# Diffusion backbone, two layers: first modulation in column halves, three up-projection tiles multiplied token tile by token tile

### What is the reference?

```python
mod = (jax.nn.silu(cond) @ lp['w_ada'] + lp['b_ada'])[:, None, :]      # w_ada: 1024 x 6144
sh1, sc1, g1, sh2, sc2, g2 = jnp.split(mod, 6, axis=-1)
h = rmsnorm(x, lp['norm1']) * (1 + sc1) + sh1
proj = h @ lp['w_in']
...
x = x + g1 * y
h = rmsnorm(x, lp['norm2']) * (1 + sc2) + sh2
u = conv3(h @ lp['w_up'], lp['conv_ff'])                                # w_up: 1024 x 5632
ua, ub = jnp.split(u, 2, axis=-1)
x = x + g2 * ((jax.nn.silu(ua) * ub) @ lp['w_down'])
```

### Which lines change?

At the start of a layer the w_ada items of shift and scale are cut otherwise: an item is now 256 rows by 512 columns (loaded in rows of 2 KB), and the first eight items hold the first column half of shift and of scale, the other eight the second half. The first half is multiplied, transposed and turned into gains for tiles 0 to 3; the second half is multiplied right away in layer 1, and after item 0 of w_in in layer 0. ScalarE modulates tiles 0 to 3 before it moves the second half. In layer 0 the constants are loaded in five parts, the masks and rotary tables last, and the first three w_in items are loaded ahead of the second eight w_ada items; TensorE prepares the conditions before it transposes the tokens. In the feed-forward three up-projection items are multiplied together, tile of H by tile of H; the context part of the roots is first copied out of its PSUM bank (SQ), which the third item uses. The diff, cut to its core:

```diff
@@ -481,7 +482,7 @@
 
             if l == 0:
                 return AS0[:, x % NAS, :], as_in[x % NAS], 16 * (x // NAS + 1)
-            return (BS_D[:, x, :] if x < 2 else BS_H[:, x - 2, :] if x < 12 else BS_N[:, x - 12, :]), bs_in[x], 16
+            return (BS_H[:, x, :] if x < 10 else BS_D[:, x - 10, :] if x < 12 else BS_N[:, x - 12, :]), bs_in[x], 16
...
@@ -670,12 +671,18 @@
 
         @block.sync
         def _(sp):
-            sp.dma_start(K[:, :], consts).then_inc(const_in, 16)
+            def constant(c0, c1, landed_):
+                sp.dma_start(K[:, c0:c1], consts[:, c0:c1]).then_inc(landed_, 16)
+
+            constant(K_ID, K_ID + P, const_in)
+            sp.dma_start(CR[0:8, :], c.rearrange("a (k p) -> (a k) p", p=P)).then_inc(c_in, 16)
+            sp.dma_start(CR[8:16, :], c_ctx.rearrange("(k p) -> k p", p=P)).then_inc(c_in, 16)
             for i in range(TT):
                 src = x_sample[0, P * i:P * (i + 1), :] if i < QT else x_prompt[0, :, :]
                 sp.dma_start(XIN[:, i, :], src).then_inc(x_in[i], 16)
-            sp.dma_start(CR[0:8, :], c.rearrange("a (k p) -> (a k) p", p=P)).then_inc(c_in, 16)
-            sp.dma_start(CR[8:16, :], c_ctx.rearrange("(k p) -> k p", p=P)).then_inc(c_in, 16)
+                if i == 0:
+                    constant(K_ONE, K_ONE + P, ones_in)
+                    constant(K_MH, K_N, ones_in)
...
-                sp.dma_start(rows, ada_src(l, x)).then_inc(landed_, 16)
+                h, sc, kp = x // 8, x // 4 % 2, x % 4
+                src = w_ada[l, 2 * P * kp:2 * P * (kp + 1), D * sc + 512 * h:D * sc + 512 * (h + 1)]
+                sp.dma_start(rows.rearrange("p (k n) -> p k n", k=2),
+                             src.rearrange("(k p) n -> p k n", p=P)).then_inc(landed_, 16)
...
-                    for x in range(8 * ADA_A):
+                    for x in range(8):
...
+                    elif r == RAW - 1:
+                        for x in range(8, 16):
+                            stage_ada(0, x)
+                        constant(K_MASK, K_ONE, rest_in)
+                        constant(K_SEL, K_MH, rest_in)
...
+                    for x in (10, 11):
+                        stage_ada(l + 1, x)
+                    sp.wait_ge(w_used, l * NW + (SPL + NW - 4))
+                    for x in range(10):
+                        stage_ada(l + 1, x)
+                    sp.wait_ge(x_pre, (l + 1) * KT)
+                    for x in range(12, NBS):
...
-                for s in range(NPROJ, NPROJ + NOUT + 2):
+                for s in range(NPROJ, NPROJ + NOUT + 3):
                     item(l, s)
                 norm_root(l * 2 + 1)
                 for t in range(KT):
                     prompt_columns(l, t)
                 s0 = NPROJ + NOUT + 2
-                for s in range(s0, s0 + 4):
+                for s in range(s0 + 1, s0 + 4):
...
-            def first_move(l, sc):
-
-                act.wait_ge(aw_used, l * (8 * ADA_A) + 8 * sc + 8)
-                if sc:
-                    act.wait_ge(ada_tr, l * 3 + sc)
-                copy(R[:, :], PS[:, sc, 0:256]).then_inc(ada_ev, 1)
+            def first_move(l, h):
+
+                act.wait_ge(aw_used, l * (8 * ADA_A) + 8 * h + 8)
+                if h:
+                    act.wait_ge(ada_tr, l * 3 + h)
+                copy(R[:, :], PS[:, 7 * h, 0:256]).then_inc(ada_ev, 1)
...
-                first_move(l, 1)
                 item(l, 0)
-                act.wait_ge(mod_ok, l * 2 + 1)
                 for t in range(KT):
+                    if t == 4:
+                        first_move(l, 1)
+                    if t % 4 == 0:
+                        act.wait_ge(mod_ok, l * 3 + 1 + t // 4)
                     modulate(l * 2, 0, t)
-                    if t == 1:
-                        item(l, 1)
+                    if t in (1, 3, 5):
+                        item(l, (t + 1) // 2)
 
 
                 for ch in range(len(TOKEN_CHUNKS)):
                     mine = [s_ for s_, item_ in enumerate(TOKEN_ITEMS) if item_[0] == ch]
-                    for s_ in mine[2 if ch == 0 else 1:]:
+                    for s_ in mine[4 if ch == 0 else 1:]:
...
@@ -1098,10 +1119,12 @@
                     square(l * 2 + 1, t)
                     if t == KT - 2:
                         item(l, NPROJ + NOUT + 1)
+                        item(l, NPROJ + NOUT + 2)
+                act.wait_ge(bc_mm, l * 2 + 2)
+                copy(SQ[:, 0, 0:P], PS[:, 5, P:2 * P]).then_inc(root_copy, 1)
                 for t in range(KT):
                     modulate(l * 2 + 1, 1, t)
-                    if t == 4:
-                        item(l, NPROJ + NOUT + 2)
+                item(l, NPROJ + NOUT + 3)
                 act.wait_ge(gs_mm, l * 8 + 8)
                 copy(RG[:, :], PS[:, 7, 0:256]).then_inc(ada_ev, 1)
 
...
-                    if e != 2:
-                        item(l, s0 + {0: 3, 1: 4, 3: 5}[e])
+                    if e < 2:
+                        item(l, s0 + 4 + e)
...
+            pe.wait_ge(c_in, 32)
+            tr(PS[:, 6, 0:16], CR[:, :]).then_inc(c_tr, 1)
+
+            pe.wait_ge(c_silu, 1)
...
+            def first_products(l, x):
+
+                rows, landed_, value = staged(l, x)
+                pe.wait_ge(landed_, value)
+                h, sc, kp = x // 8, x // 4 % 2, x % 4
+                for kk in range(2):
+                    for g in range(4):
+                        ins = mm(PS[32 * g:32 * g + 32, 7 * h, P * sc:P * (sc + 1)], CT[:, 2 * kp + kk, :],
+                                 rows[:, 512 * kk + P * g:512 * kk + P * (g + 1)],
+                                 kp == 0 and kk == 0, kp == 3 and kk == 1)
+                ins.then_inc(aw_used, 1)
...
-                for x in range(8 * ADA_A):
-                    rows, landed_, value = staged(l, x)
-                    pe.wait_ge(landed_, value)
-                    ada_products(x % 8, PS[:, x // 8, 0:256], rows, x % 8 == 0, x % 8 == 7).then_inc(aw_used, 1)
-                    if l and x == 5:
+                for x in range(8):
+                    first_products(l, x)
+                    if l and x == 1:
                         pe.wait_ge(x_fin, l * KT + 6)
                         vector_rows()
-                    if x == (1 if l else 8):
+                    if x == (3 if l else 4):
                         first_sums(l * 2)
                         last_sums(l * 2)
-                    if x == (4 if l else 11):
-                        spread_roots(l * 2)
-                    if x == 12:
-                        ada_rows(l * 6, PS[:, 2, :]).then_inc(ada_tr, 1)
-                ada_rows(l * 6 + 1, PS[:, 4, :]).then_inc(ada_tr, 1)
+                spread_roots(l * 2)
+                ada_rows(l * 6, PS[:, 2, :]).then_inc(ada_tr, 1)
+
+                def late_products():
+
+                    for x in range(8, 16):
+                        first_products(l, x)
+                if l:
+                    late_products()
...
+                    if s == 0:
+                        if l == 0:
+                            late_products()
+                        pe.wait_ge(ada_ev, l * 6 + 2)
+                        rows_of(PS[:, 7, 256:512], R).then_inc(ada_tr, 1)
...
@@ -1574,7 +1617,10 @@
                     pe.wait_ge(w_lo, l * NW + (RAW + s + 2))
                     for k in range(KT):
                         pe.wait_ge(h_lo, l * (2 * KT) + (KT + k + 1))
-                        for e in range(2):
+                        for e in range(3):
+                            if e == 2 and k == 0:
+                                pe.wait_ge(w_lo, l * NW + (RAW + s + 3))
+                                pe.wait_ge(root_copy, l + 1)
                             ins = three(halves(e), wslot(l, s + e), P * k, (H_hi[:, k, :], H_lo[:, k, :]),
                                         k == 0, k == KT - 1)
                             if k == KT - 1:
...
-                for e in range(2, 4):
+                for e in range(3, 4):
...
-                for t in range(2):
-                    normalise(N, t)
+                normalise(N, 0)
 
             def normalise(N, t):
                 if t < 2:
@@ -1745,11 +1794,16 @@
                 else:
                     dve.wait_ge(hf, N * (2 * KT) + (2 * t - 2))
                 v.tensor_tensor(XN[:, t % 2, 0:NLAT], X[:, t, 0:NLAT], PS[:, 6, :], ALU.mult)
-                v.tensor_tensor(XN[:, t % 2, CTX0:CTX0 + P], X[:, t, CTX0:CTX0 + P], PS[:, 5, P:2 * P],
-                                ALU.mult).then_inc(xn, 1)
-
-            def norm_rest(N):
+                if N % 2:
+                    dve.wait_ge(root_copy, N // 2 + 1)
+                v.tensor_tensor(XN[:, t % 2, CTX0:CTX0 + P], X[:, t, CTX0:CTX0 + P],
+                                SQ[:, 0, 0:P] if N % 2 else PS[:, 5, P:2 * P], ALU.mult).then_inc(xn, 1)
+
+            def norm_rest(N, middle=None):
+                normalise(N, 1)
                 for t in range(KT):
```

(63 more changed lines are left out.)

### What did one profiled run look like?

One profiled execution on the slowest core, in us unless ns is written; L12 is line 12 of the kernel. 1 busy time (PEld: TensorE's weight loads), 2 busy tenths in 40 slices (PEclk: granted clock), 3 DMA queues, 4 the chain that ended last, 5 costly groups with the idle time before them and its releaser, 6 DMA issues.

```text
span 1744.1 us, 29770 instructions
## 1 busy us (share of the span) xinstructions
PE 1668.3 (96%) x11742; PEld 1507.7 (86%) x11742; DVE 996.5 (57%) x1604; ACT 590.2 (34%) x1085; POOL 553.2 (32%) x313
## 2 busy tenths in 40 slices
PE   6999988999999999999989999899999999999998
PEld 4888555798999999999968965568899999999997
DVE  4275455237766666666832844541476666666675
ACT  3423444425222222222352234452342222222224
POOL 1354010233433333443325510112333333333332
PEclk8999999999999999999999999999999999999999
DMA  8322520231222222222722344004122222222221
GB/s 325 105 76 79 182 76 1 87 120 49 84 74 72 72 72 72 72 73 73 268 54 80 97 127 149 24 13 157 49 62 79 77 72 72 72 73 79 77 73 61
DMA packets 148449, 156.17 MB, mean 90 GB/s; under 512 B 8280, under 2 KB 118404, under 8 KB 148356
## 3 DMA queue, kind: packets, MB, share of 16 engines
q1 hardware_dynamic: 148356, 154.87, 28.2%
HBM read 151.54 MB, written 3.31 MB: 89 GB/s over the span
## 4 chain that ended last, share of the span: by engine, by line
PE 84%; ACT 5%; DVE 5%; issue 2%; POOL 2%; DMA 1%; SPq 1%; ACTq 0%; DVEq 0%; POOLq 0%
PE PS L1182 79%; PE PS L1186 4%; ACT HF L947 1%; ACT PT L919 1%; POOL SS L887 1%; DMA AS<-in_w_ada_dram 1%; DVE H_lo L1754 1%; ACT PR L1055 1%; ACT H_hi L919 1%; POOL W_lo L859 1%; ACT W_hi L919 0%; DVE CF L2019 0%; DVE X L1780 0%; DVE XN L1747 0%; DVE CF L2022 0%
## 5 line engine op out<-in xcount | busy, mean ns | idle before, releaser
L859 POOL TENSOR_TENSOR W_lo<-RW,W_hi 128x1024 fp32r<-128x1024 f32 (+1 forms) x184 | 482.7, 2632 | 886.2 <-ACT W_hi L919 886.2
L1182 PE MATMUL PS<-H_hi,W_hi 128*128 128x384 f32 x1856 | 576.1, 310 | 10.8 <-DVE H_lo L1754 6.5
L1182 PE MATMUL PS<-H_hi,W_lo 128*128 128x384 f32 x1856 | 576.5, 311 | 0.0
L1182 PE MATMUL PS<-H_lo,W_hi 128*128 128x384 f32 x1856 | 576.0, 310 | 0.0
L1182 PEld LDWEIGHTS PS<-H_hi,W_hi 128*128 128x128 f32 x1856 | 351.7, 190 | 13.4 <-issue 9.5
L1182 PEld LDWEIGHTS PS<-H_hi,W_lo 128*128 128x128 f32 x1856 | 350.4, 189 | 0.0
L1182 PEld LDWEIGHTS PS<-H_lo,W_hi 128*128 128x128 f32 x1856 | 350.3, 189 | 0.1
L919 ACT ACTIVATE W_hi<-RW 128x1024 fp32r<-128x1024 f32 (+1 forms) x184 | 191.3, 1047 | 102.5 <-PE PS L1182 102.5
L1182 PE MATMUL PS<-G_hi,W_hi 128*128 128x384 f32 x704 | 218.8, 311 | 2.2 <-DVE G_lo L2032 2.2
L1182 PE MATMUL PS<-G_lo,W_hi 128*128 128x384 f32 x704 | 218.1, 310 | 0.0
L1182 PE MATMUL PS<-G_hi,W_lo 128*128 128x384 f32 x704 | 217.9, 309 | 0.0
(11 more groups left out here) (196 smaller groups left out, 1886.5 us busy)
## 6 DMA issues: line engine op xcount, KB each, us to landing
RW<-in_w_up_dram SPq DMA_DIRECT2D x88, 512.0 KB, 3.7
RW<-in_w_ada_dram SPq DMA_DIRECT2D x48, 512.0 KB, 4.0
RW<-in_w_down_dram SPq DMA_DIRECT2D x44, 512.0 KB, 3.6
RW<-in_w_in_dram SPq DMA_DIRECT2D x28, 512.0 KB, 3.7
AS<-in_w_ada_dram SPq DMA_DIRECT2D x16, 512.0 KB, 11.7
GS<-in_w_ada_dram SPq DMA_DIRECT2D x14, 512.0 KB, 6.9
BS_H<-in_w_ada_dram SPq DMA_DIRECT2D x10, 512.0 KB, 10.1
RW<-in_w_out_dram SPq DMA_DIRECT2D x32, 128.0 KB, 2.8
```

Source lines behind the costliest of these rows:

```text
L859: nc.gpsimd.tensor_tensor(W_lo[:, slot, 0:width], RW[:, raw, 0:width], W_hi[:, slot, 0:width].bitcast(F32), ALU.subtract).then_inc(w_lo, 1)
L1182: return nc.tensor.matmul(out, lhsT, rhs, start=start, stop=stop, skip_group_check=True)
```

### How long did it take before?

| what | value |
|---|---|
| median of 3 runs | 1748.97 us (1747.81 to 1749.28) |
| the profiled execution, its own time | 1746.09 us |
| its span in the profile | 1744.1 us |
| TensorE matmuls busy | 1668.3 us (96%), 11742 instructions |
| weight loads / VectorE / ScalarE / GpSimd busy | 1507.7 / 996.5 / 590.2 / 553.2 us |
| mean granted TensorE clock | 0.989 |
| first product of W_in with H | 40.4 us |
| TensorE waiting for H_lo | 13.9 us in 8 waits, the longest 3.7 us |
| one W_hi copy (ScalarE), mean | 1047 ns |
| one W_lo subtraction (GpSimd), mean | 2632 ns |

### Faster or slower?

The edit hardly moved the run time (-0.39%).

The changed kernel takes 1740.93 us, median of 7 runs (1739.41 to 1744.40); the kernel before, on the same chip, 1748.97 us (1746.68 to 1749.64). The ratio is 0.9961, 95% interval 0.9950 to 0.9972: 8.0 us faster by the medians, half of what was forecast. The ratio puts the gain at 6.8 us (4.9 to 8.7).

What follows compares the result with a forecast made beforehand. TensorE was taken to bound the kernel nearly everywhere except at the starts of the stages changed. From 1749 us, 11 (layer 0), 4 (layer 1) and 1 (feed-forward) were subtracted: 1733 us, range 1726 to 1741.

Steps and rivals of the forecast that it cites:

- the start of layer 1: Start of layer 1: half of 64 small matmuls, about 4 us, move into TensorE's 3.7 us idle time; 4 us gained.
- Layer 0, forecast 11 us: Start of layer 0: the main work starts in effect at 43.7 us before; after, four tiles done near 46 us; 11 us gained.
- the first products of H would come near 26 us: Start of layer 0: some 7 MB needed first instead of 12 MB, at about 0.4 MB/us; first products near 26 instead of 40.4 us.
- some 5 us for them: Layer 0, after item 0: the late eight halves take some 5 us, partly waiting for their landing near 34 us.
- not at 46 as forecast: Layer 0: after item 0 and the late halves, two more tiles take 6.7 us, so four tiles are done near 46 us.
- The strongest way to slower: Half-width loads run at half rate, late halves land 20 us later, each feed-forward start loses 3 us: about 1757 us; slower 0.03.
- The feed-forward starts, forecast 1 us: Feed-forward starts: third tile fills H_lo waits, about 2 us per layer; nearly nothing is left, 1 us for both layers.
- a new wait: Feed-forward: the fourth tile's conversion can begin only when item 0 frees its slot; about 1.8 us lost per layer.

### Why was the prediction wrong?

The forecast was 1733 us, a gain of 16; measured were 1740.93 and 8.0. The measured time lies at the upper edge of the range. The direction was right, two of the three terms of the sum were not.

**The main cause of the gain: the start of layer 1.** The forecast gave it 4 us, for half of the small w_ada matmuls moving into the idle time after them. That price was read for 64 matmuls; the window from 880 to 890 us holds 96 of them, busy for 5.93 us. With that start alone put back into the order of before, the changed kernel took 1750.20 us against 1749.03 for the kernel before (ratio 1.0006, 0.9997 to 1.0016), so nothing measurable of the gain is left without the new start of layer 1; from its roots to its head roots the trace shows 61.02 instead of 69.75 us. (The roots are GpSimd's power at the norm, the head roots its power after the token projections.) The whole is more than the forecast had, for two reasons.

- Up to the first product of H the gain is 6.3 us (8.41 us after the roots instead of 14.73). Moving the late eight w_ada items (the second column half) out of the way is 1.9 us of this in the trace: with all sixteen multiplied first, and the rest as changed, it took 10.33 us. At the first transposition it is still 3.7 us (2.67 us after the roots instead of 6.40), close to the 4 of the forecast. Behind it some of this is lost on VectorE: the small operation that forms the first gains took 1.52 us instead of 0.17, since it now falls beside GpSimd's first W_lo and ended with it. The other 4.4 us come with the rest of the rearrangement, which no run took apart: four items instead of two ahead of the sums, the vectors transposed ahead of the roots, one move and one transposition less on the way, and a clock that stayed up: the granted clock was 1.00 from 880 to 900 us, against 0.85 and 0.83 before, and the spreading of the roots took 1.38 us instead of 2.50. The clock's part is not the change's alone: in two other profiles with this same start it was 0.83 from 880 to 890 us, and the first product came 9.8 us after the roots instead of 8.4.
- From the first product on it is 2.4 us (52.61 instead of 55.02 us to the head roots). The diff also moves two weight conversions on ScalarE ahead, those of the third and fourth item of w_in, to the fourth and sixth tile of H; the forecast had no term for it. Before, TensorE waited 1.04 us for the third item, and its first products ran at the lower clock, 0.76 us instead of 0.47.

The second point is the condition of the first, and the main cause of the measured gain is that both stand in one diff. With only those two conversions moved back, the kernel took 1748.72 us (ratio 0.9998, 0.9989 to 1.0006): the first product came as early as in the changed kernel, and TensorE then waited 4.49 us for GpSimd's W_lo and ran at a granted clock of 0.68 in the window from 910 to 920 us, which holds the end of that wait. With only the late eight put back ahead of the modulation it took 1747.74 us (0.9993, 0.9984 to 1.0002). So either edit alone takes nearly all of the gain back. The earlier modulation without the earlier conversions brings 1.6 us in the trace and nothing that can be measured in the time. The Trainium skill (TensorE: Matmul & The Clock Gate, "Part 1: The HAM clock gate") says that the clock follows how busy the array has recently been and falls to 1.2 GHz after idleness; the trace agrees: from 911.2 to 916 us, right behind the 4.49 us wait, the granted clock is 0.50.

**Layer 0, forecast 11 us, measured next to nothing.** The step that failed is that the first products of H would come near 26 us; they came at 37.85. I divided the megabytes needed first by the rate of the loads and left out the chain that doesn't depend on w_ada, from the tokens over their transposition, eight squares with six additions, the sums and the roots. It ended as late as before: GpSimd took the root at 28.70 us against 28.89. Before the change it was hidden, since the chain waited for w_ada until 24.55 us while the sum had been ready since 22.2 (kernel before, VectorE and GpSimd):

```profile
17.69 4.56 DVE L1723 TENSOR_TENSOR SUM<-SUM,SQ 128x644 f32<-128x644 f32 x5 [0.87 <-ACT SQ L939]
28.89 1.17 POOL L867 TENSOR_TENSOR NS<-NS,K 128x5 f32<-128x5 f32 x1 [28.46 <-DVE NS L1731]
```

Two runs show the swap: with most of the squares and additions left out, the changed kernel had its root 3.2 us and its first product 3.2 us earlier (34.66 against 37.85 us; the spread of the start leaves 2.1 to 3.4 us of this), while the same cut in the kernel before changed nothing (ratio 1.0004, its root at 30.18 us). TensorE's timeline of the changed kernel:

```profile
23.85 2.29 PE L1205 MATMUL PS<-K,SUM 128*128 128x1 f32 x10 [2.88 <-DVE SUM L1773]
26.01 2.27 PE L1205 MATMUL PS<-K,SQ 128*128 128x1 f32 x10
28.21 2.79 PE L1205 MATMUL PS<-AS,CT 128*32 128x128 f32 x48
30.93 2.21 PE L1205 MATMUL PS<-K,NS 128*128 128x128 f32 x10
...
37.85 0.77 PE L1205 MATMUL PS<-W_hi,H_hi 128*128 128x512 f32 x1 [4.49 <-DVE H_lo L1808]
...
47.36 3.70 PE L1205 MATMUL PS<-AS,CT 128*32 128x128 f32 x128
51.57 0.44 PE L1209 MATMUL PS<-K,R 128*128 128x128 f32 x2 [0.50 <-ACT R L937]
```

The wait of 2.88 us for SUM is the new bound, and everything behind it up to the first products runs near the lower clock (0.62 and 0.67 from 20 to 40 us). The first product is earlier by 2.6 us. Then the late eight halves, which before stood ahead of the saturated stretch, stand inside it: 3.70 us, a wait of 0.50 and the transposition. The forecast had some 5 us for them, which was the right size; it only had too little to be set against. The third and fourth tile then end near 51.8 + 30 x 0.233 = 58.8 us (30 products, which start 0.233 us apart there), not at 46 as forecast, and not before the 57.03 of the old kernel. The strongest way to slower that was forecast, loads with rows of 2 KB at half the rate, didn't show: where the loads set the pace, an item came every 1.35 us, against 1.28 us with rows of 4 KB before.

With the start of layer 0 put back (but its w_ada items still cut in halves) the ratio was 0.9974, against 0.9961; with layer 1 put back instead, so that only layer 0 and the feed-forward stay changed, 1.0006. The first would give layer 0 some 2 us, the second none. The first is against a start slower than that of before (its first product came at 44.23 us, not at 40.47), so 2 us is about the most that the start of layer 0 can be worth. The traces of the unaltered starts show none of it: head roots at 96.3 to 97.6 us in five profiles of the new one, at 95.5 and 97.1 in two of the old.

**The feed-forward starts, forecast 1 us, measured 0.** The forecast was 2 us a layer gained in waits for H_lo and 1.8 us lost in a new wait, which by itself makes 0.4 us and not 1. The two prices were about right: 1.49 us of waits for H_lo removed in layer 0, 1.66 us of wait for the fourth item's low part added. With this part alone put back the ratio was the same, 0.9961 (0.9948 to 0.9974).

**What stays open.** With all sixteen halves first in layer 1 the kernel took 5.6 us more, and its one trace shows 1.9 of them in that stretch. The rest lies largely in the attention of layer 1 and behind it, where windows at a lower clock come and go: over the ten profiles of the two kernels and their eight variants that attention took 299.8 to 303.6 us. Such windows are not all of it: in the two runs of this kernel with a mean granted clock of 0.989 it took 1744.98 and 1745.72 us, while the kernel with only the feed-forward put back, whose start of layer 1 is the changed one, took 1740.09 and 1740.31 in its two runs with the same mean. Where the other microseconds lie, one profile a kernel doesn't show. Nor was the kernel before run with the two conversions alone moved ahead, so what they bring by themselves is open.

### What carries over to other kernels?

Before a first load is shortened, list every chain that meets the load's result, and give each its own time: a chain that ends 2 us earlier than the load is the next bound, and it was here. Work that is deferred has to land in an idle stretch; in layer 1 it did, in layer 0 it landed in saturated time. And when one operand comes earlier, see that the other operand's preparation on another engine moves with it, in the same diff, since the wait that appears otherwise costs its own length and then a stretch at the lower clock.

### What did the runs show of the hardware?

- A wait of 4.49 us of TensorE, at the start of layer 1 with the two weight conversions moved back, was followed by 4.8 us at a granted clock of 0.50 (911.2 to 916 us); products that start 0.23 us apart in the rest of that stretch started 0.43 us apart. The wait and what followed it cost 7.1 us. The wait at the start of layer 0 (also 4.49 us, ahead of 37.85) says nothing on this, since the clock was at 0.62 and 0.67 around it anyway.
- The granted clock in the attention, where TensorE has many short waits (16 a layer for PT, the longest 0.9 us), differs between executions: at 250 to 290 us it was 1.00 in the profile of before and down to 0.83 in that of the changed kernel. The attention of layer 0 took 299.8 us in the one and 303.6 in the other. The Trainium skill (TensorE: Matmul & The Clock Gate, "Part 1: The HAM clock gate") says of the slow matmuls at the start of a kernel that their number differs from run to run, since the chip's watch on activity is not aligned to that start; the ten profiles show a difference of this kind in the middle of a kernel, from 299.8 to 303.7 us for the same work. A comparison of two single traces has to be made stage by stage for this reason.
- Cutting a product of 32 output rows and 256 columns into two of 128 columns cost nothing: 64 matmuls of 128 columns took 1.95 us (changed, at 883.99 us, clock 1.00), 24 of 256 columns 1.50 us (before, at 399.26 us, clock 1.00 from 399 to 401); that is 0.030 and 0.063 us each.
- A small operation of VectorE that fell into a GpSimd subtraction ended only with it. The gains of the first tiles in layer 1, kernel before and changed (timelines of VectorE):

```profile
890.32 0.17 DVE L1774 SCALAR_TENSOR_TENSOR AB<-MOD,VT 128x16 f32<-128x16 f32 x1
```

```profile
888.30 1.52 DVE L1824 SCALAR_TENSOR_TENSOR AB<-MOD,VT 128x8 f32<-128x8 f32 x1
```

  The one of 0.17 us has twice the columns. In the changed kernel GpSimd's W_lo ran from 887.42 to 889.80 us, so that the long one (888.30 to 889.82) ended with it; before the change W_lo began at 890.61, after the short one. This stood on the way to the first modulated tile and cost it some 1.3 us. The same operation (AB, 128x8) stands four times in each of the eight profiles with the new items (the changed kernel and seven variants). The 18 that began inside a subtraction of GpSimd took 0.36 to 1.54 us, and each ended within 0.05 us after it; the 14 others took 0.17 us. Another small operation of VectorE at 888.10 us, inside the same subtraction, took 0.17 us, so it is not every one; that one reads PSUM and one SBUF tile (PS, VT), the stretched one two SBUF tiles (MOD, VT). The pattern is read from the traces; no run took it apart.
